# The latent attention's up projections: three products of rounded parts instead of a float32 product

### What does this kernel compute?

```
cq  = rms_norm(h @ w_in[:, 0:384],   g_q)       # latent of the queries, 384 wide
ckv = rms_norm(h @ w_in[:, 384:640], g_kv)      # latent of keys and values, 256 wide
q      = cq  @ w_uq     # 384 x 768: 8 heads x (64 plain + 32 rotated)
k_nope = ckv @ w_uk     # 256 x 512: 8 heads x 64
v      = ckv @ w_uv     # 256 x 512
```

### Which lines change?

The three weight matrices are laid out in three stripes of the ring (`u_stripes`, 128 x 2048 each, the third only partly filled), between those of `mix_in` and of `mix_out`, so that `mix_out` has stripes 8 to 11 instead of 5 to 8. The latents are split into `c_hi` and `c_lo` (128 x 2560), and the 34 float32 products become 34 times three float32r matmuls. The three DMAs of their own go away. The rest of the diff merges semaphores (`pool_pads` into `fill`, `gate_in` and `gain_in` into `side_in`) to make room for two new ones.

```
+    add("mla_u", [("u_stripes", i, "cols", 0) for i in range(3)])
+U_QUERIES = {0: (1, 0), 1: (1, 3), 2: (1, 8), 3: (2, 0), 4: (0, 8), 5: (0, 11)}
+U_KEYS = {0: (0, 14), 1: (1, 6), 2: (1, 11), 3: (2, 3)}
...
 mix_in_scalar (s from 0 to 4)
                 if s:
                     ahead_hi(act, MI + s)
+                if s == 4:
+                    act.wait_ge(mi_fix, 5)
+                    act.wait_ge(mod_stripes, 2 * KD)
+                    for part in LATENTS:
+                        nc.scalar.activation(c_hi[:, part, :], latents[:, part, :], ACT.Copy).then_inc(c_rounded, 1)
...
 mix_in_vector
             mod_copy(dve, 1)
+            dve.wait_ge(mi_fix, 5)
+            for n, part in enumerate(LATENTS):
+                dve.wait_ge(c_rounded, n + 1)
+                nc.vector.tensor_tensor(c_lo[:, part, :], latents[:, part, :], c_hi[:, part, :].bitcast(F32),
+                                        ALU.subtract).then_inc(c_rest, 1)
             mod_store(dve, 0, 1, 1)
...
         def q_tensor(pe, cols, bank, done, starts=False):
             for k in range(3):
-                made = nc.tensor.matmul(psum[:, bank, :], w_uq[:, k, P * cols:P * (cols + 1)], cq[:, k, :],
-                                        start=k == 0, stop=k == 2)
+                made = three(psum[:, bank, :], u_weight(U_QUERIES[cols], k), (c_hi[:, k, :], c_lo[:, k, :]), k == 0, k == 2)
...
         def first_projections_tensor(pe):
-            pe.wait_ge(small_in, 80)
-            pe.wait_ge(mi_fix, 5)
+            begin_stripe(pe, MU)
+            pe.wait_ge(c_rest, 2)
             pe.wait_ge(mi_evac, 6)
...
 first_projections_scalar, at its end
                 nc.scalar.activation(k_slot(h)[64:96, :], scr[64:96, 1, :], ACT.Copy).then_inc(k_shared, 1)
+            split_hi(act, MU + 2)
             act.wait_ge(k_shared, 4)
 first_projections_vector, at its end
             q_rope_vector(dve, 1)
+            split_lo(dve, MU + 2)
...
 mla_scalar, in head h after its exponentials and copies
+                if h in (1, 5):
+                    split_hi(act, MO + h // 4)
 mla_vector, at the end of head h
+                if h in (2, 6):
+                    split_lo(dve, MO + h // 4)
...
 the DMAs of SyncE
-            for i in range(3, AT["mix_out"]):
+            for i in range(3, AT["mla_u"]):
                 load(sp, i, stripe_source(i))
-            sp.dma_start(w_uv, a["mla_w_uv"][0].rearrange("(k p) n -> p k n", p=P)).then_inc(small_in, 16)
             sp.wait_ge(piece_turned, KD)
-            sp.dma_start(w_uk, a["mla_w_uk"][0].rearrange("(k p) n -> p k n", p=P)).then_inc(small_in, 16)
             sp.dma_start(w_pool, a["pool_w"][0].rearrange("g p n -> p g n")).then_inc(small_in, 16)
             sp.dma_start(tab_mla, a["rope_mla"].rearrange("p (s t) -> p s t", s=2)).then_inc(small_in, 16)
-            for i in range(AT["mix_out"], AT["mix_out"] + 2):
-                load(sp, i, stripe_source(i))
-            sp.wait_ge(mod_stripes, 2 * KD - 1)
-            sp.dma_start(w_uq, a["query_columns"].rearrange("(k p) n -> p k n", p=P)).then_inc(small_in, 16)
-            for i in range(AT["mix_out"] + 2, AT["ffn0"]):
+            for i in range(AT["mla_u"], AT["ffn0"]):
                 load(sp, i, stripe_source(i))
```

More of the change, by code:

```diff
@@ L168, in build @@
         pt_mla = view(4096, 1536)
-        w_uv = view(4096, 2, 512)
-        cq = view(5632, 3, TT)
+        latents = view(5632, 5, TT)
         ckv = view(7168, 2, TT)
-        w_uq = view(8192, 3, 768)
-        w_uk = view(10496, 2, 512)
+        c_hi = nc.alloc_sbuf_tensor_at("c_hi", [P, 5, TT], F32R, offset=u_at + 4 * 8192)
+        c_lo = nc.alloc_sbuf_tensor_at("c_lo", [P, 5, TT], F32R, offset=u_at + 4 * 5632)
         w_pool = view(11520, 4, P)
@@ L1128, in build @@
                      9: []}
+        LATENTS = (slice(0, 3), slice(3, 5))
         def mi_bank(n):
@@ L1168, in mix_in_scalar @@
                         nc.scalar.activation(scr[:, 3 + n % 3, :], bank, ACT.Square).then_inc(mi_sq, 1)
-                        dst = cq[:, n, :] if n < 3 else ckv[:, n - 3, :]
-                        nc.scalar.activation(dst, bank, ACT.Copy,
+                        nc.scalar.activation(latents[:, n, :], bank, ACT.Copy,
                                              scale=par[:, 1, 88 + n:89 + n]).then_inc(mi_evac, 1)
@@ L1195, in mix_in_vector @@
                         dve.wait_ge(mi_evac, k + 1)
-                        nc.vector.tensor_tensor(cq[:, k, :], cq[:, k, :], rinv[:, :], ALU.mult).then_inc(mi_fix, 1)
+                        nc.vector.tensor_tensor(latents[:, k, :], latents[:, k, :], rinv[:, :],
+                                                ALU.mult).then_inc(mi_fix, 1)
                 if s == 3:
@@ L3403, in laid_out @@
     qk_columns = qk_columns.reshape(1, D, -1, 64)[:, :, heads.reshape(-1)][:, :, :, order].reshape(1, D, -1)
-    query_columns = np.concatenate([w_uq[:, :, :NOPE].reshape(QR, -1), w_uq[:, :, NOPE:].reshape(QR, -1)], 1)
+    queries = np.concatenate([w_uq[:, :, :NOPE].reshape(QR, -1), w_uq[:, :, NOPE:].reshape(QR, -1)], 1)
+    queries, keys, values = (np.asarray(x, np.float32).reshape(-1, P, x.shape[-1])
+                             for x in (queries, inputs["mla_w_uk"][0], inputs["mla_w_uv"][0]))
+    u_stripes = np.zeros((3, P, STRIPE), np.float32)
+    for k in range(2):
+        u_stripes[0, :, 512 * k:512 * (k + 1)] = values[k]
+    for tile, (i, b) in U_QUERIES.items():
+        for k in range(3):
+            u_stripes[i, :, P * (b + k):P * (b + k + 1)] = queries[k][:, P * tile:P * (tile + 1)]
+    for tile, (i, b) in U_KEYS.items():
+        for k in range(2):
+            u_stripes[i, :, P * (b + k):P * (b + k + 1)] = keys[k][:, P * tile:P * (tile + 1)]
     return {"x_columns": tokens.T.reshape(KD, P, TT).transpose(1, 0, 2), "parameters": parameters,
-            "query_columns": query_columns, "qk_columns": qk_columns, "gqa_columns": gqa_columns,
+            "u_stripes": u_stripes.reshape(3, P, KD, 256), "qk_columns": qk_columns, "gqa_columns": gqa_columns,
             "mod_pieces": w_mod.transpose(3, 1, 0, 2, 4).reshape(KD, P, KD, T), "mix_stripes": np.stack(stripes_in)}
```

63 lines of the change are left out of this document (39 added, 24 removed).

### What did one profiled run look like?

One profiled execution on the slowest core, in us unless ns is written; L12 is line 12 of the kernel. 1 busy time (PEld: TensorE's weight loads), 2 busy tenths in 40 slices (PEclk: granted clock), 3 DMA queues, 4 the chain that ended last, 5 costly groups with the idle time before them and its releaser, 6 DMA issues.

```text
span 1570.1 us, 23006 instructions
## 1 busy us (share of the span) xinstructions
PE 1542.8 (98%) x9150; PEld 1300.0 (83%) x9150; DVE 1124.8 (72%) x1405; ACT 739.4 (47%) x961; POOL 65.9 (4%) x111
## 2 busy tenths in 40 slices
PE   8999999999999999999999999999999999999998
PEld 4665768888788887888999989999899888978887
DVE  5437546788888867756767778767885777787776
ACT  4426435223232236755544464444785765564343
POOL 0050110000000001000000000000000000000000
PEclk9999999999999999999999999999999999999999
DMA  9830364344556322414655655655366323636552
GB/s 388 335 124 1 125 243 149 134 161 137 187 214 251 125 79 84 131 55 134 207 189 166 211 156 188 212 180 188 116 197 197 117 85 115 208 117 213 188 187 81
DMA packets 169754, 258.09 MB, mean 164 GB/s; under 512 B 4336, under 2 KB 147184, under 8 KB 164176
## 3 DMA queue, kind: packets, MB, share of 16 engines
q1 hardware_dynamic: 162160, 213.53, 40.6%
q0 software_dynamic: 7376, 43.26, 7.5%
q10 hardware_dynamic: 144, 0.26, 0.1%
HBM read 255.99 MB, written 1.05 MB: 164 GB/s over the span
## 4 chain that ended last, share of the span: by engine, by line
PE 88%; DVE 4%; ACT 4%; issue 2%; DMA 1%; POOL 0%; SPq 0%; DVEq 0%; ACTq 0%; POOLq 0%
PE psum L381 55%; PE psum L400 14%; PE psum L407 7%; PE psum L1389 1%; ACT w_hi L353 1%; PE psum L1242 1%; PE psum L1362 1%; PE psum L1369 1%; PE psum L1411 1%; DVE w_lo L363 1%; PE psum L1401 1%; DMA U<-in_mod_pieces 1%; PE psum L2701 1%; DVE scr L2991 0%; PE psum L811 0%
## 5 line engine op out<-in xcount | busy, mean ns | idle before, releaser
L363 DVE TENSOR_TENSOR w_lo<-w_raw,w_hi 128x2048 fp32r<-128x2048 f32 x186 | 426.2, 2292 | 119.1 <-ACT w_hi L353 118.8
L353 ACT ACTIVATE w_hi<-w_raw 128x2048 fp32r<-128x2048 f32 x184 | 351.1, 1909 | 241.9 <-PE psum L381 182.3
L381 PE MATMUL psum<-h_hi,w_hi 128*128 128x256 f32 (+1 forms) x1128 | 380.9, 338 | 6.6 <-DVE h_lo L687 1.8
L381 PE MATMUL psum<-h_lo,w_hi 128*128 128x256 f32 (+1 forms) x1128 | 372.9, 331 | 0.0
L381 PE MATMUL psum<-h_hi,w_lo 128*128 128x256 f32 (+1 forms) x1128 | 372.9, 331 | 0.0
L400 PE MATMUL psum<-h_hi,w_hi 128*128 128x512 f32 x1056 | 268.5, 394 | 3.5 <-DVE h_hi L687 1.8
L381 PEld LDWEIGHTS psum<-h_hi,w_hi 128*128 128x128 f32 x1128 | 214.0, 190 | 42.3 <-issue 20.0
L381 PEld LDWEIGHTS psum<-h_lo,w_hi 128*128 128x128 f32 x1128 | 214.2, 190 | 20.2 <-issue 1.1
L381 PEld LDWEIGHTS psum<-h_hi,w_lo 128*128 128x128 f32 x1128 | 214.1, 190 | 20.2
L400 PEld LDWEIGHTS psum<-h_hi,w_hi 128*128 128x128 f32 x1056 | 189.3, 189 | 40.3 <-issue 5.3
L381 PE MATMUL psum<-a_hi,w_hi 128*128 128x256 f32 (+1 forms) x528 | 167.8, 318 | 0.8 <-DVE a_lo L2127 0.4
(11 more groups left out here) (342 smaller groups left out, 1748.7 us busy)
## 6 DMA issues: line engine op xcount, KB each, us to landing
w_raw<-in_ffn_w_up SPq DMA_DIRECT2D x44, 1024.0 KB, 5.0
w_raw<-in_w_gu SPq DMA_DIRECT2D x44, 1024.0 KB, 5.1
U<-in_w_mod POOLq DMA_DIRECT2D x32, 1024.0 KB, 5.5
w_raw<-in_ffn_w_down SPq DMA_DIRECT2D x22, 1024.0 KB, 5.0
w_raw<-in_w_down SPq DMA_DIRECT2D x22, 1024.0 KB, 5.0
w_raw<-in_w_in SPq DMA_DIRECT2D x15, 1024.0 KB, 5.3
w_raw<-in_qk_columns SPq DMA_DIRECT2D x14, 1024.0 KB, 5.0
U<-in_mod_pieces SPq DMA_DIRECT2D x8, 1024.0 KB, 16.3
```

The source lines that it names most:

```text
L353: nc.scalar.activation(w_hi[:, i % RING, :], w_raw[:, i % RING, :], ACT.Copy).then_inc(hi_made, 1)
L363: nc.vector.tensor_tensor(w_lo[:, i % RING, :], w_raw[:, i % RING, :], w_hi[:, i % RING, :].bitcast(F32), ALU.subtract).then_inc(lo_made, 1)
L381: return [nc.tensor.matmul(dst, x, y, start=start and q == 0, stop=stop and q == 2, skip_group_check=True) for q, (x, y) in enumerate(pairs)]
```

### What were the times without the change?

| what | value |
|---|---|
| median of 3 runs | 1571.75 us (1571.46 to 1572.56) |
| the profiled execution's own time | 1571.85 us |
| span in its trace | 1570.1 us |
| TensorE busy | 1542.8 us, 98% |
| VectorE, ScalarE, GpSimd busy | 72%, 47%, 4% |
| mean granted TensorE clock | 0.999 |
| the stage of the up projections and heads in the trace | 98.3 to 181.2 us |

### What was predicted before the run?

TensorE's list (busy 98%) bounds the kernel: -6.05 + 0.5 + 4.65 - 0.37 + 0.53 + 0.7 + 0.8 + 1.35 = +2.1, +1.9 by hand-overs, taken as +2.0 on 1571.75: 1573.7 us, range 1571.0 to 1577.0.

### Faster or slower?

Run time stayed within half a per cent, up by 0.29%.

The changed kernel takes **1576.66 us** (median of 8 runs, 1575.53 to 1576.77), the kernel before 1571.61 (8 runs, 1571.22 to 1572.56): a ratio of 1.0029, 95% interval 1.002 to 1.0038. That is 5.05 us more. The forecast was 1573.7; the measured time is that of the rival in which TensorE's clock falls in the new gap (1575.3), and 1.4 us beyond it. The prediction had called everything up to 1574.9 the same time and had given a slowdown 0.31; by that yardstick this is a slowdown, 0.3 us inside the upper end of the range.

What follows compares the result with a forecast made beforehand.

Steps and rivals of the forecast that it cites:

- the rival in which TensorE's clock falls in the new gap: Scores of head 1 take twice as long at 1.2 GHz, adding 1.5 to 1.7 us: 1575.3 us, chance 0.27.
- part 1: TensorE's 34 products: three float32r matmuls at 0.228 us replace each float32 product, 6.05 us less on TensorE's list.
- part 2: Splitting latents before 98.30 us: 2.4 us on ScalarE, 2.9 on VectorE, hidden in 3.2 us of slack, price nothing.
- part 3: Third stripe's split delays head 0's maxima: TensorE stands still 4.65 us, scores of head 1 at 121.2 against 120.30.
- the statement on GpSimd: GpSimd may start pooling near 92 us and be done by 116, in front of the third stripe's split.
- The rival's mechanism: GpSimd's last instructions lie on VectorE's split at 115.9 to 118.1: up to 1.2 us, 1574.9 us, chance 0.08.
- part 4: `mix_out`'s first two splits in the heads: TensorE waits before transposes of heads 2, 4 and 6, final shift 1.9 us.
- the choice among the cases: Chances given: forecast of 1573.7 us 0.55, falling clock 0.27, GpSimd in VectorE's way 0.08, gain survives 0.07, something else 0.03.
- The rival's price: Falling clock behind the gap: doubled scores of head 1 put 1.5 to 1.7 us onto the chain; chance 0.27.

Runs made afterwards that it cites:

- both_nopool: Changed kernel, third stripe's split ahead of the rotations, `mix_out`'s splits in VectorE's idle time, GpSimd's pooling cut to one tiny operation per group: 1567.65 us.
- mo_moved: Changed kernel with `mix_out`'s first two stripes' splits moved to where VectorE is idle (head 3, behind head 7): 1575.02 us, ratio 1.0019.
- fill: Changed kernel with 4 unused float32 products on TensorE in the gap ahead of the scores of head 1: 1574.19 us, ratio 1.0016.
- late: Changed kernel with the third stripe's split at heads 1 and 3, `mix_out`'s at head 3, head 5 and behind head 7: 1568.44 us, ratio 0.9978.
- before_gap: Kernel before with three unused VectorE subtractions ahead of head 0's maxima, opening a TensorE gap: 1581.19 us, ratio 1.0061.
- late_pool: `late` with GpSimd waiting for the scores of head 0 before it pools: 1574.71 us, ratio 1.002.
- fill2: Changed kernel with 2 unused float32 products, half of `fill`, in the gap ahead of the scores of head 1: 1575.91 us, ratio 1.0022.
- gap_fill6: `before_gap` with 6 unused float32 products (12 records) on TensorE in the gap: 1578.89 us, ratio 1.0047.

### Why was the prediction off by 3 us?

**The bound and the products (part 1) held.** The list of products ends at 112.18, 112.1 forecast, and the scores of head 0 start at 112.66, 112.6 forecast. The three products run at 0.228 each.

**The latents' split (part 2) was hidden,** though not at the cost put down: `c_lo` took 3.82 us instead of 2.9, beside GpSimd's first addition (2.88 alone in `both_nopool`). It ended at 95.8 where 98.3 was wanted.

**The gap (part 3) had the right cause and size** (4.66, forecast 4.65), but the agreement to 0.01 us is luck: the keys' tile ended at 116.86 instead of 116.55, and the scores of head 1 started at 121.52 instead of 121.2, mostly since `w_lo` took 2.56 instead of 2.29. Two errors of 0.3 us cancel. Here the statement on GpSimd was half wrong. It did start early (91.54, "near 92"), but was not done by 116: it lost 2.4 us behind `c_lo` in two multiplications (3.61 instead of 1.23) and ran until 119.6, so it lay beside the split after all. VectorE had the better of it: 0.27 us, not 1.2, while GpSimd's last operation took 3.19 instead of 1.26. The rival's mechanism was there at a quarter of its price.

**The stalls of the heads (part 4) were right in place and a little high in size:** 0.48, 0.49 and 1.18 against 0.6, 0.7 and 1.25. `mo_moved` shows that the first and the last are the two new splits. The second, at head 4, stays in every variant: TensorE's savings simply run into VectorE's part of the head there.

**The step that failed is the choice among the cases,** and in it the line "Against: at the start nothing had ever run, here TensorE worked until just before". The falling clock had 0.27, and it is what happened. Leave it out, and the forecast stands: `fill`, which removes the clock and nothing else, took 1574.19, less the 0.3 of its session 1573.9, for 1573.7. The gap's length had been worked out to a hundredth and the trace had one gap of that length in it, with records of double length behind it (the first four of that shape took 3.24 us, 4.56 to 7.80, where four later ones take 1.7; the profile's granted clock reads 1.00 there all the same, so at the start the clock is inferred from the records). That was the only evidence there was, and it had been set against an argument without a row. The Trainium skill (TensorE: Matmul & The Clock Gate, HAM oscillation) had it right, that a wait between bursts lets the gate go back to half clock; by this rule, the trace agrees (0.64 granted from 122 to 131 us).

**The rival's price was too small as well.** It counted the scores only (1.5 to 1.7). Measured are 2.7 us between heads 1 and 2 (2.1 in the trace of `mo_moved`), since the half rate held over all the scores of head 1 (2.35 us more than in `fill`) and over the first four records of the products behind them (0.97 more). The half rate lasted 6.9 us, from the first score to 128.4. At the program's start ten records lost 1.5 us, which is some 3 us at half rate; behind the gap in mid-stream it lasted more than twice as long.

**Of the gain,** 6.05 us were there, and `late` keeps 3.6 of them. Its four waits are 2.1 us, of which 0.37 stood there before; some 0.7 of the difference I could not assign to a row.

### What carries over to other kernels?

A split that stands ahead of the maxima in a strict queue does not cost its own 2.3 us but the whole turn of three engines, so place such work where the same engine's timeline shows it idle for that long, and walk its list once more with the new position. When a change opens a gap of several microseconds in TensorE's list, add to the gap the price of half rate behind it, taken from the records that follow it and not only from the first group; a few products of constants in the gap are a quick test, and here a repair worth 2.8 us. When VectorE's SBUF operations and GpSimd's share a stretch, price both at the duration that rows of overlapped work show.

### What did the runs show of the hardware?

- **Half clock after a gap in mid-stream.** A gap of 4.66 us in full work brought half rate for 6.9 us in the profiled execution. The clock was still at 1.00 from 121.0 to 121.5 us, so it fell as the work came back. In the gap of 6.50 us of `before_gap` it was at 0.50 from 125.5 us on, a microsecond before the scores, and stayed so until about 132; only 5.6 us of it lay on work. Behind the gap of 2.95 us it fell late, inside the scores, and gaps of 1.22 and 1.45 us left it at the full rate. In `late_pool` 2.43 us were enough, after a wait of 0.28 before the transposes and others before that.
- **GpSimd and VectorE share something that works by whole instructions.** One scaling of 128 x 512 took 1.0 us beside GpSimd and 0.35 without; `c_lo` 3.82 and 2.88; GpSimd's subtraction 3.19 and 1.26. In the changed kernel that subtraction stands from 116.43 to 119.62, and VectorE's `w_lo` ended at 118.50: its last 1.1 us are about its whole length alone. Reductions and copies whose input is in PSUM took the same (0.69, 1.41) beside it. The Trainium skill (SBUF — State Buffer, Terms) says of their port pair that the loser "fully blocks"; the trace agrees: GpSimd lost 1.9 us behind `w_lo`, and `w_lo` had lost 0.27.
- **The first microseconds are not the same each time.** The ten records of filler at the program's start (five float32 products) took 5.99 us in the profiled execution of before, and in those of two of the kernels here:

```profile
4.44 6.78 PE L457 MATMUL psum<-const 128*128 128x512 f32 x10 [4.44 <-DMA const<-in_const_base]
```

```profile
4.45 7.60 PE L457 MATMUL psum<-const 128*128 128x512 f32 x10 [4.45 <-DMA const<-in_const_base]
```

The first is the changed kernel, the second `late`; nothing differs in their code up to there. The 0.8 us between these two arrive whole at the stage of the change (the weight split at 87.25 stands at 88.07 in `late`). Those between the kernel before and the changed one do not: before had a wait of 1.03 us for a DMA at 14.15 that took them up.
- **The clock can fall once near 18 us, in some executions.** In the traces of `fill2` and `gap_fill6`, and in no other here, it does. The stretch from 18 to 22 us in `gap_fill6` and then in the kernel before, whose code is the same there:

```profile
18.00:22.00 4.00, 3.90 (x18) 3.83 (x19) 3.00 (x7) 0.77 (x1) 0.00 (x0) 0.57 0.99 417
```

```profile
18.00:22.00 4.00, 3.80 (x26) 3.16 (x30) 3.78 (x10) 1.07 (x2) 0.00 (x0) 1.00 1.00 421
```

Everything behind it is 1.1 us later. The ten records at the start are no cause of it (6.30 us in `gap_fill6`, 6.91 in `before_gap`, which has no such fall), and what is stays open. So places in two traces are to be compared from a common row shortly before the stretch in question, and the time of an execution is to be read beside its clock.
